# Even mixer: bias, cache and Fourier tables loaded in the middle of the first stage, to a place of their own

### Which function is being tuned?

```python
def neighbourhood_attention(q, k, v, ck, cv, rpb):
    ...
        bias = rpb[:, row_bias_idx[None, :, None], col_bias_idx[:, None, :]]
        s_loc = jnp.einsum('bwhd,brwkhd->bhwrk', qr, kw).astype(jnp.float32) * scale
        s_loc = (s_loc + bias[None].astype(jnp.float32)).reshape(B, H, GRID_W, kr * kc)
        s_ctx = jnp.einsum('bwhd,bphd->bhwp', qr, ck).astype(jnp.float32) * scale
        p = jax.nn.softmax(jnp.concatenate([s_loc, s_ctx], axis=-1), axis=-1).astype(v.dtype)
    ...
def fourier_mix(u):
    ...
    y = jnp.fft.fft2(ug, axes=(1, 3), norm='ortho').real
    ...
def even_mixer(hp, hs, ck, cv, w_in, w_out, rpb):
    ...
    ys = jnp.concatenate([neighbourhood_attention(qs, ks, vs, ck, cv, rpb), fourier_mix(fs)], axis=-1) @ w_out
```

### What does the change do?

`bias`, `ck`, `cv` and `dft` get a place in SBUF behind all tiles of the first stage. Their loads no longer wait for the end of that stage: they are issued on the SyncE queue between the last w1 chunk and the first w2 chunk of the first stage. The four selects come directly behind the last conditioning load that GpSimd issues for the first stage, ahead of those of the mixer.

```diff
--- before.py
+++ after.py
@@ -201,11 +201,7 @@
         kT = at("kT", [P, 4, T])
         vtok = at("vtok", [P, TB, NAW])
         fT = at("fT", [P, 4, T])
-        bias = at("bias", [P, HEADS, SLOTS, GRID_W])
-        ck = at("ck", [P, NAW])
         ckT = at("ckT", [P, 4, P])
-        cv = at("cv", [P, NAW])
-        dft = at("dft", [P, C_END - C_DG])
         nk = at("nk", [P, NAW])
         prob = [at(f"prob{i}", [P, T]) for i in range(3)]
         probT = [at(f"probT{i}", [P, T]) for i in range(2)]
@@ -213,6 +209,13 @@
         assert arena[0] + 2 * 24 * 4 <= SBUF_END
         ssum = at("ssum", [P, 24])
         srec = at("srec", [P, 24])
+
+        arena[0] = max(arena[0], nc.sbuf_base)
+        bias = at("bias", [P, HEADS, SLOTS, GRID_W])
+        ck = at("ck", [P, NAW])
+        cv = at("cv", [P, NAW])
+        dft = at("dft", [P, C_END - C_DG])
+        assert arena[0] <= SBUF_END
         ab = xf[:, :, :].rearrange("p k t -> p (k t)").rearrange("p (b g c) -> p b g c", b=TB, g=4)
 
         QUADS = 4
@@ -486,7 +489,6 @@
             def load_mix0():
 
 
-                sp.wait_ge(s_used, BASE[1])
                 sp.dma_start(ck[:, :], cache_k[0, 0].rearrange("t h d -> t (h d)")).then_inc(s_kv, 16)
                 sp.dma_start(cv[:, :], cache_v[0, 0].rearrange("t h d -> t (h d)")).then_inc(s_kv, 16)
                 sp.dma_start(dft[:, :], consts[:, C_DG:C_END]).then_inc(s_kv, 16)
@@ -519,6 +521,8 @@
                     with sp.Fori(first, FT // 2) as i:
                         for slot in range(2):
                             load_w1(n0 + 2 * i + slot, slot, w1, (2 * i + slot) * P)
+                    if s == 0:
+                        load_mix0()
                     with sp.Fori(0, KT) as i:
                         for half in range(2):
                             load_w2(n0 + FT + 2 * i + half, half, w2, half, i * P)
@@ -531,8 +535,6 @@
                         cols = [part * D + pair * 256 for pair, part in HG_ORDER]
                     for i, col in enumerate(cols):
                         load_square(n0 + i, i % 2, w_in[0], col)
-                        if kind == "mix0" and i == 2:
-                            load_mix0()
                     for i in range(4):
                         load_square(n0 + n_in + i, i % 2, w_out[0], 256 * i)
 
@@ -595,12 +597,11 @@
                                         channel_multiplier=sign).then_inc(s_bias, 1)
 
 
+            pool.wait_ge(s_rpb, 16 * 2 * HEADS)
+            for n_sel in range(4):
+                window(n_sel)
             for i in range(n_pairs[1]):
                 load_pair(pair_at[1] + i + 1, (pair_at[1] + i + 1) // per_layer, 1)
-                if i == 1:
-                    pool.wait_ge(s_rpb, 16 * 2 * HEADS)
-                    for n_sel in range(4):
-                        window(n_sel)
             def block_products(pair):
                 b = pair % 2
                 pool.wait_ge(s_dec, 2 * pair + 2)
```

### Where does the old version spend its time?

How to read it: one execution, slowest core, us unless ns; L and a number is a source line. 1 busy time by engine, 2 the same in 40 slices (tenths; PEclk the granted TensorE clock), 3 DMA queues, 4 the chain that set the end, 5 groups by cost and what they waited for, 6 DMA issues and landing times.

```text
span 1662.0 us, 29412 instructions
## 1 busy us (share of the span) xinstructions
PE 1608.9 (97%) x11138; PEld 1557.3 (94%) x11138; DVE 1110.8 (67%) x1942; ACT 678.6 (41%) x913; POOL 144.9 (9%) x196
## 2 busy tenths in 40 slices
PE   5999999989999999999999999999999989999998
PEld 3999999978889999999999999989999889999997
DVE  4788876654546888866788886566677768743333
ACT  3444422434325434322544432266666534444223
POOL 0000000031010100000000000003122000000000
PEclk8999999999999999999999999999999999999999
DMA  9666656675334666556466655554232334544342
GB/s 315 177 189 177 189 161 169 197 202 191 126 101 139 194 188 182 173 159 171 126 196 182 188 166 173 170 172 156 92 114 84 109 102 139 164 127 126 105 124 88
DMA packets 349452, 261.88 MB, mean 158 GB/s; under 512 B 15305, under 2 KB 326978, under 8 KB 349378
## 3 DMA queue, kind: packets, MB, share of 16 engines
q1 hardware_dynamic: 326178, 191.09, 39.8%
q0 software_dynamic: 18432, 67.12, 12.7%
q10 hardware_dynamic: 4768, 2.62, 0.5%
HBM read 257.65 MB, written 3.15 MB: 157 GB/s over the span
## 4 chain that ended last, share of the span: by engine, by line
PE 88%; DVE 5%; ACT 2%; SPq 2%; issue 1%; DMA 1%; POOL 1%; DVEq 0%; POOLq 0%; ACTq 0%
PE bank L1547 25%; PE bank L1549 25%; PE bank L1548 24%; PE bank L1701 2%; PE bank L1565 1%; DVE w_lo L993 1%; PE bank L1577 1%; PE bank L1715 1%; PE bank L1716 1%; PE bank L1706 1%; SPq L508 1%; PE bank L1688 1%; POOL bias L593 1%; ACT w_hi L636 1%; DMA first_ada<-in_ada_w 1%
## 5 line engine op out<-in xcount | busy, mean ns | idle before, releaser
L993 DVE TENSOR_TENSOR w_lo<-w_raw,w_hi 128x2048 fp32r<-128x2048 f32 (+1 forms) x188 | 391.3, 2081 | 317.5 <-ACT w_hi L636 316.1
L1547 PE MATMUL bank<-xh,w_hi 128*128 128x384 f32 x1568 | 533.4, 340 | 4.6 <-DVE w_lo L993 3.4
L1549 PE MATMUL bank<-xh,w_lo 128*128 128x384 f32 x1568 | 524.6, 335 | 0.0
L1548 PE MATMUL bank<-xl,w_hi 128*128 128x384 f32 x1568 | 524.3, 334 | 0.0
L636 ACT ACTIVATE w_hi<-w_raw 128x2048 fp32r<-128x2048 f32 (+1 forms) x188 | 325.5, 1731 | 271.4 <-PE bank L1549 262.9
L1547 PEld LDWEIGHTS bank<-xh,w_hi 128*128 128x128 f32 x1568 | 294.4, 188 | 9.7 <-issue 7.1
L1548 PEld LDWEIGHTS bank<-xl,w_hi 128*128 128x128 f32 x1568 | 294.6, 188 | 0.4
L1549 PEld LDWEIGHTS bank<-xh,w_lo 128*128 128x128 f32 x1568 | 294.3, 188 | 0.0
L1016 DVE SCALAR_TENSOR_TENSOR acc<-ada,cond,acc 128x256 f32<-128x256 f32 x644 | 283.3, 481 | 9.8
L1547 PE MATMUL bank<-gg,w_hi 128*128 128x384 f32 x768 | 261.3, 340 | 0.0
L1549 PE MATMUL bank<-gg,w_lo 128*128 128x384 f32 x768 | 258.5, 337 | 0.0
(11 more groups left out here) (203 smaller groups left out, 1622.1 us busy)
## 6 DMA issues: line engine op xcount, KB each, us to landing
w_raw<-in_ffn_w SPq DMA_DIRECT2D x176, 512.0 KB, 5.0
ada<-in_ada_w POOLq DMA_DIRECT2D x128, 512.0 KB, 4.0
w_raw<-in_mix_w_in SPq DMA_DIRECT2D x56, 512.0 KB, 4.6
w_raw<-in_ffn_w SPq DMA_DIRECT2D x64, 384.0 KB, 3.7
w_raw<-in_ffn_w SPq DMA_DIRECT2D x64, 320.0 KB, 4.1
first_ada<-in_ada_w SPq DMA_DIRECT2D x8, 1024.0 KB, 12.7
w_raw<-in_mix_w_out SPq DMA_DIRECT2D x16, 512.0 KB, 4.6
bias<-in_na_rpb SPq DMA_DIRECT2D x16, 96.0 KB, 7.2
```

Of the source, the lines that this page charges most:

```text
L993: nc.vector.tensor_tensor(w_lo[slot][:, 0:size], w_raw[slot][:, 0:size], w_hi[slot][:, 0:size].bitcast(F32), ALU.subtract).then_inc(s_lo, 1)
L1547: nc.tensor.matmul(out, ah, bh, start=first, stop=False)
L1548: nc.tensor.matmul(out, ah, bl, start=False, stop=False)
L1549: return nc.tensor.matmul(out, al, bh, start=False, stop=last)
```

### How long did it take before?

| | |
|---|---|
| time, median of 3 runs | 1665.34 us (1663.64 to 1665.82) |
| time of the profiled execution | 1663.64 us |
| its span | 1662.0 us |
| TensorE busy | 1608.9 us, 97% |
| VectorE busy | 1110.8 us, 67% |
| ScalarE busy | 678.6 us, 41% |
| GpSimd busy | 144.9 us, 9% |
| SyncE's queue of loads, share of 16 DMA engines | 39.8% |
| GpSimd's queue of loads, share of 16 DMA engines | 12.7% |

### What happened to the run time?

New time over old: 1.0056, so slower.

After the change the kernel takes 1676.05 us (median of 11 runs, 1671.34 to 1679.14), against 1666.37 us for the kernel before in 11 runs (1662.73 to 1673.63). The ratio is 1.0056, with a 95% interval from 1.0042 to 1.007: 9.7 us longer, where 3.5 us less was forecast. The profiled execution took 1675.10 us; its span is 1673.4 us, 11.4 us above that of before.

A forecast was written before the change was run, and what follows sets the result against it. The prediction took TensorE to bound the kernel. A 5 us gain in the mixer less 1.5 us lost in the first stage gave 3.5 us saved: 1661.8 us, between 1657 and 1666.

The forecast's parts named there:

- The gain in the mixer: Early even mixer: TensorE's idle times, 3.65 + 0.57 = 4.2 us, should go, with thin weight loads 5 us in all.
- 1.5 us for the first stage: First w2 chunk of the first stage: TensorE's wait behind the moved loads, taken as 1.5 us lost.
- the median landing: First w2 chunk, first stage: if it lands in 4.3 us, TensorE hardly waits.
- The slow case: First w2 chunk, first stage: landing in 8.8 us as in the mixer, split by about 235.3, TensorE waits 3.6 us.
- the masks now run while VectorE has slack: First stage: the moved masks were claimed to run while VectorE has slack; no separate size given.
- The rival that the prediction named: First stage: bias loads slow conditioning loads, VectorE falls behind, TensorE loses 9 us: 1669 us; slower had chance 0.1.

### Why was the prediction wrong?

The main cause of the slower time is the block of 19 loads in the queue that also brings the weights. TensorE waited 5.73 us for the first w2 chunk behind it, and then worked at half clock until 243 us. With the same loads issued one or two at a time between the weight loads the kernel took 1665.29 us, 0.9981 of the kernel before, instead of 1676.05 us, 1.0056 of it.

*By stretches of the two traces.* From the SiLU of the w1 chunk before the last to the first products of the norm, the first stage took 335.30 - 223.05 = 112.3 us, against 325.21 - 222.93 = 102.3: 10.0 us longer. Of this 5.73 + 0.45 us are waits (the second for hidden values that came late), and some 17 products that started 0.32 instead of 0.174 us apart (the mean from 225.72 to 231.47 us, before the wait) cost 17 x 0.146 = 2.5 us; 1.3 us are not assigned. With the loads spread, and the masks still at the stage's end, the same stretch took 331.31 - 228.79 = 102.5 us. The mixer, norm included, came out even, 187.0 us against 186.7, and all that follows is 1.0 us longer, which no run assigns.

*The gain in the mixer: right in mechanism, near in size, but given back.* The prediction put 5 us on the idle time of TensorE behind the bias loads and the masks in the mixer. Those waits are gone: TensorE is busy for 12.0 of 12 us where it had been busy for 8.35. The part of the mixer behind the norm took 522.3 - 344.63 = 177.7 us instead of 511.9 - 330.82 = 181.1, although its first 4 us ran at half clock, at a cost of about 2 us (an estimate: half of those 4 us). The loads' move alone brought little of it, as far as one trace of each run tells: with the loads moved and the masks put back into the mixer the same part took 180.4 us (loads in a block) and 179.5 us (loads spread), 0.7 and 1.6 us less than before. The times of the mixer's end come from the next norm's first weight loads, before and then after (columns: fastest, median, slowest ns; first and last start):

```profile
L1641 PEld LDWEIGHTS bank<-cst,xf x12: 186/192/192, 511.9 to 514.0; 128*128 128x128 f32 x12
```

```profile
L1642 PEld LDWEIGHTS bank<-cst,xf x12: 186/192/192, 522.3 to 524.4; 128*128 128x128 f32 x12
```

*The first failed step: 1.5 us for the first stage.* It came out 10.0 us longer. The prediction worked out how long TensorE would wait for the first w2 chunk behind the moved loads: 3.6 us if the chunk landed as slowly as one behind the same loads in the mixer, hardly any with the median landing; it took 1.5 us. The slow case was the one that came, and worse, with 5.73 us: the chunk went out at 224.41 us instead of 223.5, its split began 10.0 us later instead of 8.8, and its low part was ready at 237.5 instead of 235.3. A chunk queued behind a block of small pieces lands behind what is left of them, so the slow landing seen in the mixer was the one to take. The DMA view of 222 to 228 us bears this out: 1899 of 1924 packets were under 512 B, and 94 GB/s moved while the queue's packets held 78.2% of the 16 engines (q1 is SyncE's queue: packets, MB, share).

```profile
DMA packets 1924, 0.57 MB, mean 94 GB/s; under 512 B 1899, under 2 KB 1900, under 8 KB 1924
q1 hardware_dynamic: 1894, 0.47, 78.2%
```

With the queue held for as long in the kernel before, but nothing moved, the chunk's split began 4.7 us after its issue, and the kernel took 1671.28 us (1.0018 [1.0003, 1.0033]). So the hold by itself is part of the cost, 5.3 of the 10.0 us in the first stage by its trace (331.09 - 223.50 = 107.6 us), and the slow landing adds to it.

The Trainium skill, page "DMA: Bandwidth & Descriptors", section "Specifications", states that transfers need at least 512 B each for the line rate. The trace agrees in direction, with the 94 GB/s just named against 168 GB/s in the same stretch before the change, where 48 of 1116 packets were that small.

*The second: the slack was counted for one chain only.* The estimate followed the chunk through its load and split, and held it against the end of the w1 products. But the split stands in the same in-order streams as the SiLU, the product and the copy that make the hidden values of the last w1 chunks. With the queue held and nothing moved the chunk was ready in time, and TensorE still waited 2.60 us, for hidden values. A chunk that just meets its product may already have spent the slack of what stands behind it.

*The third: no price on the clock.* The prediction counted a wait of TensorE as its length. After 5.73 us of waiting the granted clock was 0.50, the lower of the two levels, 1.2 of 2.4 GHz, until 243 us; the products at that level cost another 2.5 us. The Trainium skill, page "TensorE: Matmul & The Clock Gate", section "Part 1: The HAM clock gate (the "warmup" mystery)", says that "the default state is throttled, and activity releases the throttle"; the trace agrees, with 0.50 behind the wait and 1.00 again from 243 us on, behind products.

*The fourth: "the masks now run while VectorE has slack" was wrong.* They ran from 320.47 to 332.28 us, at the end of the stage, where VectorE sums the squares for the next norm. Those six sums took 5.63 us instead of 3.52, a low part 2.27 instead of 1.63, and the norm 9.3 us instead of 5.6 between the products on either side, at half clock for its last part. With the masks back in the mixer, loads as changed, the norm took 5.6 us again and the kernel 1672.93 us (1.003 [1.0018, 1.0043]). So in these traces the masks' move gave its gain back at the stage's end. What it is worth on balance stays open: with the loads in a block the kernel took 1.0056 of the kernel before with the masks moved and 1.003 with them back, with the loads spread 0.9981 (1665.29 us) and 0.9985 (1664.74 us), and the intervals overlap in both pairs. In one trace each, the norm and the mixer together are 1.0 and 1.8 us longer with the masks moved.

The Trainium skill, page "SBUF — State Buffer", section "SBUF: two separate sides", states that a VectorE operation with two SBUF inputs and a GpSimd operation that reads SBUF exclude each other on a shared pair of ports. The trace agrees: the VectorE operations that got longer beside the masks read two SBUF tiles, while those that read one of TensorE's PSUM banks kept their times (0.73 us against 0.74 for two, 0.68 for another in both); no run here shows that it is the ports.

*The rival that the prediction named*, conditioning loads slowed until VectorE falls behind and TensorE loses 9 us in the first stage, has the outcome nearly right but not the way. The conditioning loads did land later, 8.8 us after their issue instead of 3.9 (medians, beside the moved loads and in the same stretch before), but none of VectorE's waits from 200 to 245 us is for one, and TensorE's long wait was for weights. The same small pieces spread over the stage cost nothing that the runs show.

### What carries over to other kernels?

A load moved "early" into a stage that TensorE fills can cost more than it saves if it stands in front of a weight load: hold the block's issue time plus the landing of the load behind it against the slack, and issue it in pieces of one or two between the weight loads when it is longer. Count a wait of TensorE with the products at half clock behind it, and follow the slack of every in-order engine that the late chunk passes, not only that of the chunk. Work put on GpSimd at the end of a stage meets VectorE's work for the next norm, which is on the path.

### What did the runs show of the hardware that was not expected?

- The granted clock at the stage boundary isn't decided by the masks alone. It stayed at 1.00 through the norm in the kernel before and in both runs with the masks put back. It fell to 0.50 after the change and averaged 0.68 in 330 to 340 us with the loads spread, both with masks beside the norm, but also 0.71 in 330 to 340 us in the run that only held the queue, whose norm has none. What decides it there was not tried.
- Issuing the 16 bias loads took 18.44 us in the busy first stage and 20.56 us at the mixer's start, but 1.27 to 1.99 us for two, 11.0 us for all, when they were issued in pairs. In a block, single issues took up to 2.7 us in the first stage and 3.4 us in the mixer; in pairs up to 1.3 us.
